# Projection products of the low activation part: two pieces of 128 columns against one of 256

### Which function is being tuned?

```python
def swiglu_ffn(x, w_in, w_out):
    gate, up = jnp.split(x @ w_in, 2, axis=-1)
    return (jax.nn.silu(gate) * up) @ w_out
...
    for l in range(DEPTH):                                   # first_block
        h = h + 0.5 * swiglu_ffn(rms_norm(h, ffn1_norm[l]), ffn1_w_in[l], ffn1_w_out[l])
        h = h + hybrid_mixer(rms_norm(h, mix_norm[l]), w_in[l], ...)
        h = h + memory_cross_attention(rms_norm(h, xattn_norm[l]), rms_norm(mem, mem_norm[l]),
                                       xattn_w_q[l], xattn_w_kv[l], xattn_w_o[l])
        h = h + 0.5 * swiglu_ffn(rms_norm(h, ffn2_norm[l]), ffn2_w_in[l], ffn2_w_out[l])
    return rms_norm(h, final_norm)
...
    proj = h @ w_in                                          # hybrid_layer, second_block
    ...
    merged = g[:, :, 0] * y_moba + g[:, :, 1] * y_nsa + g[:, :, 2] * y_fox
    return x + merged @ w_out
```

### What was edited?

All L413 products, and their like in `opening`, are made whole, but for those of the projection of `up` (its `cols=T if m else P` stays). In an execution 14 products are concerned: one in `opening`, one in each of the other three FFNs (f == 1), two in each layer's cross-attention queries, one in each layer's cross output, and one each in a decoder layer's z projections and output projection.

```diff
@@ opening
-                        piece = P if k == KD - 1 and f == 0 and j == 0 else T
+                        piece = T
                         for c in range(0, T, piece):
                             nc.tensor.matmul(o[:, c:c + piece], wh, lo(xs, k)[:, c:c + piece], start=False, stop=False,
                                 skip_group_check=True)
@@ ffn_pe
-                    project(pe, w, xs, KD, f % 5, "gu_full", cols=P if f == 1 else T)
+                    project(pe, w, xs, KD, f % 5, "gu_full")
@@ cross_pe
-                        project(pe, w, yx, KD, i + 1, "q_full", cols=P if i < 2 else T)
+                        project(pe, w, yx, KD, i + 1, "q_full")
...
-                    project(pe, w, xo, KD, b, "w_full", cols=P if b == CROSS_BANKS[2] else T)
+                    project(pe, w, xo, KD, b, "w_full")
@@ hybrid_pe
-                    project(pe, w, xs, KD, j % 2, "z_full", cols=T if j else P)
+                    project(pe, w, xs, KD, j % 2, "z_full")
...
-                        project(pe, w, mg, KD, b, "w_full", cols=P if j == 1 else T)
+                        project(pe, w, mg, KD, b, "w_full")
```

### Where does the old version spend its time?

How to read it: one execution, slowest core, us unless ns; L and a number is a source line. 1 busy time by engine, 2 the same in 40 slices (tenths; PEclk the granted TensorE clock), 3 DMA queues, 4 the chain that set the end, 5 groups by cost and what they waited for, 6 DMA issues and landing times.

```text
span 1764.1 us, 35889 instructions
## 1 busy us (share of the span) xinstructions
PE 1751.2 (99%) x15412; PEld 1660.0 (94%) x15412; DVE 1199.3 (68%) x1861; ACT 959.8 (54%) x1508; POOL 69.8 (4%) x32
## 2 busy tenths in 40 slices
PE   9999999999999999999999999999999999999999
PEld 8999998899999999999988899999989989889999
DVE  7775666765766666866577566766674668865676
ACT  6544567455644454545566466444564565655662
POOL 0000011400000000000113100000000000000000
PEclk9999999999999999999999999999999999999999
DMA  9665543333565665555533344556645635556332
GB/s 359 192 193 197 175 153 120 109 118 123 179 193 193 206 207 195 192 193 178 169 130 109 98 155 149 196 192 192 193 166 168 227 108 168 180 167 250 122 120 96
DMA packets 84461, 301.24 MB, mean 171 GB/s; under 512 B 9168, under 2 KB 11728, under 8 KB 84176
## 3 DMA queue, kind: packets, MB, share of 16 engines
q1 hardware_dynamic: 84160, 298.70, 50.9%
q10 hardware_dynamic: 144, 0.26, 0.1%
HBM read 297.88 MB, written 1.05 MB: 169 GB/s over the span
## 4 chain that ended last, share of the span: by engine, by line
PE 94%; DVE 3%; ACT 1%; issue 1%; DMA 0%; DVEq 0%; ACTq 0%
PE bank L408 22%; PE bank L413 21%; PE bank L415 21%; PE bank L433 3%; PE bank L429 3%; PE bank L432 3%; PE bank L748 2%; DVE w_lo L1677 1%; PE bank L675 1%; PE bank L1086 1%; PE bank L679 1%; PE bank L678 1%; PE bank L1137 1%; PE bank L908 1%; PE bank L925 1%; PE bank L1107 1%
## 5 line engine op out<-in xcount | busy, mean ns | idle before, releaser
L1677 DVE TENSOR_TENSOR w_lo<-ring,w_hi 128x1024 fp32r<-128x1024 f32 x541 | 651.0, 1240 | 94.9 <-ACT w_hi L1208 89.8
L1208 ACT ACTIVATE w_hi<-ring 128x1024 fp32r<-128x1024 f32 x541 | 561.8, 1057 | 237.9 <-PE bank L408 185.1
L408 PE MATMUL bank<-xs,w_hi 128*128 128x256 f32 x2160 | 601.5, 278 | 0.7 <-DVE w_lo L1677 0.7
L413 PE MATMUL bank<-xs,w_hi 128*128 128x256 f32 x2165 | 597.4, 276 | 0.0
L415 PE MATMUL bank<-xs,w_lo 128*128 128x256 f32 x2160 | 597.3, 277 | 0.0
L408 PEld LDWEIGHTS bank<-xs,w_hi 128*128 128x128 f32 x2160 | 405.8, 188 | 2.4 <-issue 2.0
L413 PEld LDWEIGHTS bank<-xs,w_hi 128*128 128x128 f32 x2165 | 406.2, 188 | 0.2
L415 PEld LDWEIGHTS bank<-xs,w_lo 128*128 128x128 f32 x2160 | 405.6, 188 | 0.0
L415 PE MATMUL bank<-a,w_lo 128*128 128x256 f32 x704 | 194.3, 276 | 0.0
L408 PE MATMUL bank<-a,w_hi 128*128 128x256 f32 x704 | 194.3, 276 | 0.0
L413 PE MATMUL bank<-a,w_hi 128*128 128x256 f32 x704 | 194.3, 276 | 0.0
(11 more groups left out here) (416 smaller groups left out, 2956.9 us busy)
## 6 DMA issues: line engine op xcount, KB each, us to landing
ring<-in_w SPq DMA_DIRECT2D x557, 512.0 KB, 3.4
arena<-in_mem SPq DMA_DIRECT2D x2, 1024.0 KB, 8.5
const<-in_const SPq DMA_DIRECT2D x1, 1199.0 KB, 6.8
out<-h SPq DMA_DIRECT2D x3, 256.0 KB, 2.5
dec_par<-in_dec SPq DMA_DIRECT2D x1, 695.0 KB, 11.1
h<-in_x SPq DMA_DIRECT2D x1, 512.0 KB, 7.9
h<-in_x SPq DMA_DIRECT2D x1, 260.0 KB, 4.1
ring<-in_w ACTq DMA_DIRECT2D x1, 256.0 KB, 4.3
```

Of the source, the lines that this page charges most:

```text
L408: last = nc.tensor.matmul(o, wh, hi(x, k0 + k), start=k == 0, stop=False, skip_group_check=True)
L413: nc.tensor.matmul(o[:, c:c + piece], wh, lo(x, k0 + k)[:, c:c + piece], start=False, stop=False, skip_group_check=True)
L1208: nc.scalar.activation(w_hi[:, s * UNIT:(s + 1) * UNIT], ring[:, u % RU, :], AF.Copy).then_inc(sems("w_hi"), 1)
L1677: nc.vector.tensor_tensor(w_lo[:, r * UNIT:(r + 1) * UNIT], ring[:, r, :], w_hi[:, s * UNIT:(s + 1) * UNIT].bitcast(F32), ALU.subtract).th ...
```

### How fast was the old version?

| | |
|---|---|
| time, median of 3 | 1766.57 us (1766.11 to 1770.18) |
| the profiled execution: its own time, and the span | 1765.99 us, 1764.1 us |
| mean granted TensorE clock | 0.999 |

### What was expected?

TensorE, busy 99% of the span, was taken to bound the kernel. To 1766.6 us it added 27 (FFNs) and 5 (cross, z, output products), less 0.7, giving 1797, taken as 1796 us, range 1779 to 1801.

### Faster or slower?

Run time went up by 1.6%.

| | before | after |
|---|---|---|
| time, median | 1766.34 us of 4 runs (1765.08 to 1770.18) | 1793.52 us of 4 runs (1793.04 to 1795.85) |
| span of the profiled execution | 1764.1 us | 1791.2 us |

The kernel is slower, by under two per cent but clear of the noise: after over before is 1.0156, 95% interval 1.0143 to 1.0168. By the medians it takes 27.2 us more, with 14 products fewer.

What follows compares the result with a forecast made beforehand.

Steps and rivals of the forecast that it cites:

- TensorE bounds, and nothing hides a slower product: Whole kernel: TensorE busy 99% of the span, 94% of the last-ending chain; DVE (68%) and ACT only get slack.
- The removed pieces give back about 0.05 us each, 0.7 us in all: At the 14 split products: two pieces take 0.17 us, one whole product 0.12, so removal returns about 0.7 us.
- Without a split the slow pace lasts until the next fp32 sums: In stretches behind fp32 sums: products begin every 0.1177 us instead of 0.1133 until the next such sums.
- The sum for the FFNs, about 6,170 products at 4.4 ns, 27 us: Stretches behind the opening and the three f == 1 splits: about 6,170 products, each 4.4 ns slower, 27 us.
- the sum of 31: Whole kernel: 27 + 5 = 32 us of slower products, less 0.7 returned, added to 1766.6.
- Another 5 us for cross attention, z and the output products: Stretches behind the cross, z and output product splits: about 1,150 products, each 4.4 ns slower, 5 us more.
- The strongest other side: Mixer's first projection is fast unsplit, so what runs ahead may set the pace: 1765.9 us; chance of same time 0.10.

### Why was the prediction right, and where it was off?

A split, in what follows, is a product made in two pieces of 128 columns. The main cause of the slowdown: without the splits the projection products of the four FFNs begin every 117.7 ns instead of every 113.3, for their whole length, at the same granted clock of 1.00. That is 26.9 of the 27.2 us. With the four splits of the FFNs alone put back the kernel took 1766.95 us, 1.0001 of the time before (0.9992 to 1.0011); with one split moved into the midst of each FFN the products of the second FFN came every 117.6 ns ahead of it and every 113.3 behind it, and the other three changed likewise.

- **TensorE bounds, and nothing hides a slower product.** Right. TensorE stayed at 99% of the span, and its busy time and the span grew by 27.9 and 27.1 us.
- **The removed pieces give back about 0.05 us each, 0.7 us in all.** Right in size for one (a split takes 0.17 us to the next start, a whole product 0.12), and too small to be seen in the total.
- **Without a split the slow pace lasts until the next fp32 sums.** Right for the changed kernel: each of the four long stretches was slow from its first product to the next sums, up to 1,584 products and 187 us. It is not a law, though: with a whole product added instead of a short one, one of four FFNs turned fast by itself. Nor does a split always lead to the fast pace: in the kernel before, two of the four query projections with a split went on at 0.118 us from start to start.
- **The sum for the FFNs, about 6,170 products at 4.4 ns, 27 us.** Right: 26.9 measured. (Added to 1766.6, the sum of 31 gives 1797.6, where the prediction has 1797; this changes nothing.)
- **Another 5 us for cross attention, z and the output products.** This term was too large, and it is the main reason why the forecast of 1796 lies 2.5 us above the measured 1793.5. Between the two traces these ten places cost about 1.3 us. Cross output and decoder output lost 0.5 us each, 2 in all. The cross outputs were slow in every kernel without their split; the decoder outputs came out fast without one in several executions. The z projections need no split: they are fast without one and became 0.13 us shorter each. The four queries became 0.5 us shorter together: in the second layer the first query projection with a split took 5.76 us at the slow pace, and without one 5.45 at the fast.
- **The strongest other side, that the pace is set by what runs ahead and not by the split (1765.9 us).** It fell as the explanation of the FFNs: the split in the midst changed the pace with no sums near. But it holds a part of the truth: a stretch can start in either pattern with no split in it. The z projections and the mixer's first projection are fast with none, and the third FFN, left without a split behind a fast second, came out of the sums slow. What decides between the two is open.

The Trainium skill's page "TensorE: Matmul & The Clock Gate", section "Back-to-back issue gap", gives 262 cycles at 2.4 GHz for an isolated product of 256 columns, which makes an estimate of 109 ns, and says that in a stream of loads and products both set the spacing. The trace fits the second without proving it: at one granted clock the spacing is 113.3 or 117.7 ns, both above that estimate, and a load of 192 ns in every three goes with the slower.

Open is what in the hardware keeps up the slow pattern, in which every third weight load lasts 192 ns instead of 187 or 188, and what of a short piece ends it. Its second piece begins about 60 ns behind the first, where whole products keep 113 to 118 ns. With three pieces it worked too, with a whole extra product it did not within a stretch. A bare pause of the same length was not tried in an FFN. Waits that the kernel has anyway went both ways: in the second layer's cross attention of the kernel before, with no split there, the starts came every 113 ns up to a wait at 1027.9 us, every 118 behind it, and every 113 to 114 behind two further waits at 1031.5 to 1032.3 us. So a short piece is not the only thing that can end the pattern.

### What carries over to other kernels?

When an engine is busy 99% of the time and its clock is fully granted, look at the distance between starts before looking for waits: count the instructions in equal stretches. A long stream of like instructions ran at two paces here, and a disturbance of a tenth of a microsecond at its start decided over 6 to 7 us at its end; a product that looks like waste may be what breaks the pattern. Put such a piece where the stream behind it is long, and check by the trace that the stretch is slow without it and fast with it. In short stretches there is little to win: here a split gave 0.5 us in each cross output, cost 0.13 us in each z projection, and left two of four queries slow.

### What was not expected of the hardware?

One slow pattern has a period of three loads, the same as the kernel's triple of products, yet which of the three is late differs from stretch to stretch (L413's in the third FFN, L415's in the second), 192 ns instead of 187 or 188. It can outlast waits: with the FFN splits alone put back, the first pair of the first cross attention kept 117 to 118 ns across starts 0.24 and 0.23 us apart at 396.5 us. In another place, in the second layer of the kernel before, it was gone behind such waits. And a short piece that ends it does so within about seven products: with the split at 521.80 us in the second FFN, the starts are uneven, 0.06 to 0.17 us apart, up to 522.50, and 0.34 us apart for three from then on.
